# Weight buffers divided otherwise: six raw tiles and three of each part, splits two quarters ahead

**Profiler page.** How to read it: one execution, slowest core, us unless ns; L and a number is a source line. 1 busy time by engine, 2 the same in 40 slices (tenths; PEclk the granted TensorE clock), 3 DMA queues, 4 the chain that set the end, 5 groups by cost and what they waited for, 6 DMA issues and landing times.

```text
span 1213.6 us, 15537 instructions; the slowest of 8 cores (1202.6 to 1213.6 us)
## 1 busy us (share of the span) xinstructions
PE 1041.7 (86%) x6200; PEld 787.0 (65%) x6200; DVE 895.0 (74%) x867; ACT 757.4 (62%) x715; POOL 141.5 (12%) x170
## 2 busy tenths in 40 slices
PE   1899999999999998999999987687777777676776
PEld 0788787887788886888888855364444444344443
DVE  4787475855679588679679687787877778777776
ACT  3786565656665655665666566676666666656564
POOL 1651001210021121122112100000000000000000
PEclk9999999999999999999999999899999999988989
DMA  8489787977889888888888989999999999999995
GB/s 241 143 274 323 232 274 247 289 252 247 271 274 290 274 267 281 275 284 279 274 261 276 312 274 318 331 335 331 321 330 335 332 328 317 331 325 325 329 328 181
DMA packets 52023, 349.23 MB, mean 288 GB/s; under 512 B 6114, under 2 KB 6515, under 8 KB 11504
## 3 DMA queue, kind: packets, MB, share of 16 engines
q1 hardware_dynamic: 48960, 338.24, 86.2%
q0 software_dynamic: 2992, 10.01, 2.4%
HBM read 341.61 MB, written 6.62 MB: 287 GB/s over the span
## 4 chain that ended last, share of the span: by engine, by line
PE 45%; DMA 25%; DVE 15%; ACT 8%; issue 4%; POOL 3%; SPq 0%; DVEq 0%; ACTq 0%
DMA raw<-weights 24%; DVE w_lo L1078 11%; ACT w_hi L869 7%; PE acc L647 7%; PE acc L670 7%; PE acc L648 7%; PE acc L649 6%; PE acc L671 6%; PE outs L627 4%; PE scored L627 3%; PE sums L627 2%; DMA work<-x_t 1%; POOL tots L564 1%; POOL k L551 1%; POOL a_parts L416 1%
## 5 line engine op out<-in xcount | busy, mean ns | idle before, releaser
L1078 DVE TENSOR_TENSOR w_lo<-raw,w_hi 128x2048 fp32r<-128x2048 f32 x316 | 730.6, 2316 | 217.3 <-ACT w_hi L869 214.9
L869 ACT ACTIVATE w_hi<-raw 128x2048 fp32r<-128x2048 f32 x316 | 602.3, 1911 | 183.2 <-DMA raw<-weights 161.8
L647 PE MATMUL acc<-a_parts,w_hi 128*128 128x264 f32 x880 | 253.1, 288 | 5.9 <-DVE w_lo L1078 5.9
L648 PE MATMUL acc<-a_parts,w_hi 128*128 128x264 f32 x880 | 249.5, 284 | 0.0
L649 PE MATMUL acc<-a_parts,w_lo 128*128 128x264 f32 x880 | 249.1, 283 | 0.0
L670 PE MATMUL acc<-w_hi,own_h 128*80 128x512 f32 x416 | 170.0, 409 | 12.7 <-DVE w_lo L1078 10.8
L670 PE MATMUL acc<-w_hi,own_a 128*80 128x512 f32 x320 | 133.7, 418 | 50.0 <-DVE w_lo L1078 47.2
L647 PEld LDWEIGHTS acc<-a_parts,w_hi 128*128 128x128 f32 x880 | 165.8, 188 | 13.9 <-DVE w_lo L1078 8.2
L648 PEld LDWEIGHTS acc<-a_parts,w_hi 128*128 128x128 f32 x880 | 165.9, 189 | 0.8
L671 PE MATMUL acc<-w_lo,own_h 128*80 128x512 f32 x416 | 165.4, 398 | 0.0
L649 PEld LDWEIGHTS acc<-a_parts,w_lo 128*128 128x128 f32 x880 | 165.1, 188 | 0.0
(11 more groups left out here) (213 smaller groups left out, 982.9 us busy)
## 6 DMA issues: line engine op xcount, KB each, us to landing
raw<-weights SPq DMA_DIRECT2D x316, 1024.0 KB, 8.0
raw<-weights SPq DMA_DIRECT2D x12, 256.0 KB, 7.8
work<-x_t SPq DMA_DIRECT2D x4, 528.0 KB, 10.9
st<-state_gla POOLq DMA_DIRECT2D x4, 512.0 KB, 9.6
gla_prompt<-ps POOLq DMA_DIRECT2D x8, 256.0 KB, 4.8
gla_sample<-st POOLq DMA_DIRECT2D x4, 512.0 KB, 4.2
st<-state_hgrn POOLq DMA_DIRECT2D x4, 256.0 KB, 5.8
hgrn_prompt<-ps POOLq DMA_DIRECT2D x4, 256.0 KB, 7.0
```

The costliest lines, as they stand in the source:

```text
L647: pe.matmul(sums, hi[:, cols], a_hi[:, kt, :], start=kt == 0, stop=False)
L648: pe.matmul(sums, hi[:, cols], a_lo[:, kt, :], start=False, stop=False)
L869: act.activation(w_hi[:, i % PART_N, :], raw_of(i), ACT.Copy).then_inc(hi_made, 1)
L1078: dve.tensor_tensor(w_lo[:, i % PART_N, :], raw_of(i), w_hi[:, i % PART_N, :].bitcast(F32), ALU.subtract).then_inc(lo_made, 1)
```

**Timings so far.**

| | before |
|---|---|
| median of 3 runs | 1260.58 us (1204.22 to 1281.77) |
| profiled execution: span of its slowest core | 1213.6 us |
| spans of the eight cores in it | 1202.6 to 1213.6 us |
| TensorE matmul busy | 1041.7 us (86%) |
| VectorE busy | 895.0 us (74%) |
| ScalarE busy | 757.4 us (62%) |
| read from HBM by the core | 341.61 MB |

**Computes.**

```python
h = _rmsnorm(x, norm_mix)
proj = h @ w_in                                  # 2048 x (q, k, v, gate, ... of both branches)
o_a, s_a = _chunked_gated_linear_attention(qa, ka, va, log_ga, s_gla)    # 4 heads, 256 x 512
o_b, s_b = _chunked_gated_linear_attention(qb, kb, ib, log_f, s_hg)      # 16 heads, 128 x 128
o_a = _rmsnorm(o_a, gla_norm) * jax.nn.silu(r_a)                         # o_b likewise
merged = jax.nn.sigmoid(m_a) * (o_a @ w_branch_a) + jax.nn.sigmoid(m_b) * (o_b @ w_branch_b)
x = x + merged @ w_out
hid = jnp.square(jax.nn.relu(_rmsnorm(x, norm_mlp) @ w_up))              # 2048 x 8192
x = x + hid @ w_down                                                     # 8192 x 2048
```

**Change tried.** Three constants: the buffers of raw tiles, the buffers of w_hi and of w_lo (`PART_N` each), and how many steps ahead a quarter is split. The sum of the buffers is the same, 4 + 4 + 4 before and 6 + 3 + 3 after, 8 KB per partition each.

```diff
-RAW_N, PART_N, ACC_N = 4, 4, 3
-
-AHEAD = 3
+RAW_N, PART_N, ACC_N = 6, 3, 3
+
+AHEAD = 2
```

**Effect.** New time over old: 1.0427, so slower.

The changed kernel is slower: its time is 1.0427 times that of the kernel before, 95% interval 1.0381 to 1.0473. Its median is 1256.26 us (1254.08 to 1260.31, 4 runs).

The account below looks back on a forecast made before the run. It took TensorE as the limit until about 680 us and the weight loads afterwards; 1204 us before, plus 19 (first stage), plus 3 (late stage), minus 3 (stored tiles) gave about 1223, forecast as 1224 us, within 1198 to 1256.

Parts of the forecast that it names:

- The sum: Whole kernel: 1204 + 19 + 3 - 3, about 1223 us, forecast as 1224 us.
- the late stage: Stage of own quarters alone: emptying a bank before w_hi and w_lo was to cost 3 us in all.
- The gap: Late stage: emptying (0.6), w_hi and w_lo take 4.8 us against one quarter of 1.8 us.
- the hiding: Late stage: the loads' own pace was to hide most of that gap, leaving 3 us.
- The cost of the first stage: Key and value quarters with two own ones: 5.3 us of split work against 5.1, 0.4 lost in 48 groups, 19 us.
- 6 + 3 tiles stored ahead against 4 + 4: Start of the late stage: one megabyte more stored ahead, at 316 GB/s a gain of about 3 us.
- The raw tiles: -3 us predicted: Late stage loads: DMA engines hardly rest, more loads in flight mostly lengthen each; only the stored megabyte gains, about 3 us.
- The prediction's strongest way to the other side: Late stage: 3.3 us a quarter is latency, six tiles bring 3.0, 150 quarters give 45 us: 1180 us; over 2% faster 0.12.

**Why the prediction was wrong.**

It forecast 1224 us (1198 to 1256), with chances of 0.50 for no change beyond 2% and 0.38 for slower; the ratio is 1.043, and the median of 1256.26 us lies just beyond the range. The sum had 19 us of loss, the spans have 45. The direction of the sum was right, the size was not, and the larger chance stood on no change.

The main cause of the outcome is the shorter lead of the splits: three steps to two. With that alone changed, and four raw tiles and four pairs of parts as before, the kernel is 5.9% slower (ratio 1.0588, 1.0569 to 1.0607; span 1279.8 us against 1213.6). The six raw tiles give about 20 us of it back. Three pairs of parts in place of four make no difference at a lead of two (ratios 1.0598 and 1.0588, both with four raw tiles).

- **The step that failed.** For the late stage, in which all quarters are own ones and the loads had set the pace, the sum had 3 us: "In the late stage the emptying of a bank (0.6) before w_hi and w_lo leaves 4.8 us against one quarter of 1.8; the loads' own pace hides most of it, and I take 3 us." The gap was right, the hiding was not. Between the first quarter of own quarters alone and the last hidden tile the changed kernel lost 29.4 us (341.9 against 312.5), and 36.7 us with the shorter lead alone. In the kernel before, an item of four quarters took 12.6 us, at the pace of the loads. One gap of 4.8 - 1.8 = 3 us would still have fitted in beside TensorE's 4 x 1.85 us. But each item has two such places: at the emptying of the bank, where TensorE waits 2.60 us, and where VectorE waits for TensorE's fold (the small matmuls that add up the two halves of a result), where TensorE waits 1.28 us. Gaps, four quarters and the fold made a chain of 12.9 us at a granted clock of 1.00 and of 14.4 us at 0.88, by turns: 13.8 on average over twelve items. The loads hide nothing once the chain through the other engines is the longer one: ScalarE waited 79.8 us for loads in this stage before, and not at all after. At the upper clock the chain is only 0.3 us an item longer than before. The larger part of the loss is matmul time: 257.7 us busy against 239.0, at a mean granted clock of 0.90 in place of 0.96, which is 18.7 of the 29.4 us, beside 10.7 us more in which TensorE did nothing; the sum had no term for it. With the split ahead of the stage's other work, and no buffer changed, the stage took 304.9 us at a clock of 0.99: the short lead costs here by what stands ahead of the split in the program.
- **The cost of the first stage was put down to a buffer, not to the lead.** "One part fewer costs ... With three parts, the split of the next key or value quarter waits until this one has left TensorE." It does wait, but for its turn in ScalarE's program behind the emptying of the bank, not for its pair: from 130 to 700 us w_hi waited 2.5 us in all for a pair to come free. With four pairs and the short lead the body of the first stage was as long, 599.9 us against 597.7 in the changed kernel.
- **Two stores of slack were compared by their sum.** Counting 6 + 3 tiles stored ahead against 4 + 4 is right for the loads, but what covers the time between "quarter i is through" and "quarter i+n is split" is only the quarters that are already split. Six raw tiles do nothing for that. What was lost was a lead of one quarter, 1.85 us where the next is an own one.
- **The first stage: 19 us predicted, 26.6 measured.** The prediction had 0.4 us lost in each of 48 groups of a key or value quarter and two own ones, 19 us. After the start the stage was 14.6 us longer: 9.2 us more of waits for w_lo, in 21 places and not in every group, and 5.6 us more matmul time at a clock of 0.99 in place of 1.00. That is near, but by fewer and longer waits. The prediction counted 16 matmuls in an own quarter; there are 8, of 0.23 us, and its 1.8 us for them held. What the sum had no term for was the start. There ScalarE computes the two halves of the gates, 8.1 and 6.4 us of its program, and a split stands behind each, which with the shorter lead TensorE needs at once. TensorE waited 1.3, 2.4 and 3.8 us, and from 60 to 90 us the granted clock was 0.85, an average of its two levels, 1.2 and 2.4 GHz, where before it was 1.00; 12 us were gone by the first outputs. With one split moved ahead of the second half, in the kernel with the split first in the late stage, the first scores came 7.0 us earlier. The Trainium skill ("TensorE: Matmul & The Clock Gate", Part 1: The HAM clock gate) says that the array's clock is halved unless it is busy; the trace agrees, with waits of a few us followed by the lower clock.
- **The raw tiles: -3 us predicted, about -20 measured** (1279.8 and 1277.6 us with four against 1258.5 with six, at a lead of two). The prediction took a nearly full share of the DMA engines (0.96 over all stages of own quarters, 0.99 in the first of them) to mean that more loads in flight only last longer. They do last longer, 14 us in place of 8, but a turn of six tiles (load, w_hi, w_lo) took 18.2 us where one of four took 13.1, 1.39 times as long for 1.5 times the tiles. The rate rises from 326 to 336 GB/s in the stage of own quarters when the split is put first there, and up to 344 in windows of the last stage of the changed kernel. The windows from 1100 to 1140 us, both in the last stage, show it (last column GB/s, ahead of it the DMA share). Before:

```profile
1100.00:1140.00 40.00, 30.64 (x120) 18.75 (x120) 29.47 (x19) 24.05 (x15) 0.00 (x0) 0.91 0.99 325
```

and after:

```profile
1100.00:1140.00 40.00, 28.38 (x120) 16.12 (x119) 30.72 (x19) 25.48 (x15) 0.00 (x0) 1.00 1.00 344
```

The prediction's strongest way to the other side, that a longer ring pays, was a real effect, of 20 us and not 45, measured at the short lead. The Trainium skill ("HBM Reference", Specifications (TRN2)) puts the effective bandwidth of a core at about 358 GB/s; 344 is the most that a 40 us window of the last stage shows here, and the kernel before was at 325 to 331 in such windows.

In all: 12.0 + 14.6 + 29.4 - 11.0 = 45.0 us, where the sum had 19 + 3 - 3.

That the gaps repeat in each item could have been read as a lack of buffers. The Trainium skill ("Perfetto Trace Analysis", Optimization Strategy) says that consistent bubbles "can mean there isn't enough SBUF/PSUM for the next tile to be allocated". At a lead of two it was not so here: a kernel with three pairs and one with four were equally slow (ratios 1.0598 and 1.0588), and moving the split in the program brought the stage back to the pace of the loads.

Not settled: how far the lower clock, in the first stage and in the late one, follows from the waits; no run changed the one without the other.

**What to carry to other kernels.**

Where engines run programs in order, count the lead of a producer in the consumer's time, at its shortest: here one own quarter of 1.85 us against 4.8 us of emptying, w_hi and w_lo. Then ask what stands ahead of the producer's instruction in its own program; moving it ahead of work that waits for the consumer can be worth more than a buffer (here 36 us, with no memory). And buffers at one end of a pipeline do not replace those at the other: raw tiles feed the loads (20 us here), split quarters cover the engines, and where the split stands ahead of the other work, a lead of three with three pairs stopped both engines and cost as much as it gave (ratio 1.0441 against 1.0427 with a lead of two).

**What the runs showed of the hardware.**

With the DMA engines' share at 0.99 already, six raw tiles of 1 MB instead of four raised the rate from 326 to 336 GB/s, while a load took 14 us in place of 8. By these figures about 2.5 loads were under way at a time before and 4.5 then, an estimate (rate times duration). A share of 1.00 was thus not the last of the bandwidth. And a TensorE that waits some us costs more than the wait: up to the first scores the changed kernel had 8.9 us of waits for w_lo that the kernel before had not, and was 13.5 us later there. The granted clock was 0.85 from 60 to 90 us, and the other 4.6 us are longer matmul time (64.6 us busy against 60.0). What a lower clock cost depended on what set the pace: two items of four quarters at 0.87 took 13.2 us where the loads did (11.8 to 13.0 at 1.00), and 14.4 us against 12.9 where the chain ran through TensorE.
